# Output weights applied per head instead of through a combined weight, in an 8-core hybrid encoder layer

### What does this kernel compute?

```
xn    = rms_norm(x, g_pre_mix);  proj = xn @ w_in            # 1024 -> 1440 columns
x_lru, gate, c_q, c_kv, k_r = split(proj)
y_lru = rglru(conv(x_lru)) * gelu(gate)                      # 512 columns
q_lat, q_rope = from rms_norm(c_q) by w_uq and w_ukv[..., :64]
ckv   = rms_norm(c_kv);  krope = rope(k_r)
o_lat = softmax((q_lat ckv^T + q_rope krope^T) * scale) ckv  # 8 heads x 128
w_uv  = w_ukv[..., 64:]                                      # 128 -> 64 per head
o_mla = einsum('bthr,rhv->bthv', o_lat, w_uv)                # 8 x 64 = 512 columns
mix   = concat([y_lru, o_mla]) @ w_out                       # 1024 -> 1024
x     = x + rms_norm(mix, g_post_mix)
x     = x + rms_norm(square(relu(rms_norm(x, g_pre_mlp) @ w_up)) @ w_down, g_post_mlp)
```

### What was edited?

W_comb is gone. The part w_uv of w_ukv is copied to bf16 once (`W_uv`), and each mix first forms o_mla (`v_mm`: four products of 256 columns, each with two heads' weights on two heads' o_lat; the matching 64 rows of each are kept by `omlaT_evict`, two copies on VectorE). Then the mix takes four products with each half of w_out. The output weights are loaded as f32 by SyncE's queue into the two staging buffers and rounded to bf16 on VectorE, one of 8 pieces in each set-up step; before, GpSimd's queue cast them in two loads. The set-up keeps 24 of 32 transposes and 16 of 32 products. A mix has 16 steps instead of 14, there are 8 set-up steps instead of 17, and PLAN is new throughout.

```diff
-NMIX = 14
-NCOMB = 17
+NMIX = 16
+NCOMB = 8
...
-    t.w_out_lru = sb("w_out_lru", [128, 4, D], BF16)
-    t.W_comb = sb("W_comb", [128, 8, D], BF16)
+    t.w_out_bf = sb("w_out_bf", [128, 8, D], BF16)
...
+    def v_mm(m):
+
+        pe.wait_ge(s["s_olat"], m + 4)
+        take(0, "s_omla", m + 1)
+        take(1, "s_omla", m + 1)
+        for c in range(4):
+            ins = pe.matmul(t.mm[:, c * 256:(c + 1) * 256], t.W_uv[:, c, :], t.olatT[:, 2 * c:2 * c + 2, :].rearrange("p h t -> p (h t)"),
+                            start=True, stop=True)
+        ins.then_inc(s["s_vmm"], 1)
+
     def mix_mm(m):
         pe.wait_ge(s["s_y"], m + 1)
-        pe.wait_ge(s["s_olat"], m + 4)
+        pe.wait_ge(s["s_omla"], m + 1)
...
             for ct in range(4):
-                pe.matmul(mk[:, :], t.y_lruT[m % 2][:, ct, :], t.w_out_lru[:, ct, dh * 512:(dh + 1) * 512], start=ct == 0, stop=False)
-            for h in range(8):
-                ins = pe.matmul(mk[:, :], t.olatT[:, h, :], t.W_comb[:, h, dh * 512:(dh + 1) * 512], start=False, stop=h == 7)
+                pe.matmul(mk[:, :], t.y_lruT[m % 2][:, ct, :], t.w_out_bf[:, ct, dh * 512:(dh + 1) * 512], start=ct == 0, stop=False)
+            for c in range(4):
+                ins = pe.matmul(mk[:, :], t.omlaT[:, c, :], t.w_out_bf[:, 4 + c, dh * 512:(dh + 1) * 512], start=False, stop=c == 3)
             ins.then_inc(s["s_mix"], 1)
...
     def comb(i):
-        if i % 2 == 1:
-            dve.wait_ge(s["s_prod"], 16 + i)
-            dve.tensor_copy(t.W_comb[:, i // 2, 0:512], bank[F][:, :]).then_inc(s["s_prodc_dve"], 1)
+        dve.wait_ge(s[f"d_stg{i % 2}"], 16 * (4 + i // 2 + 1))
+        dve.tensor_copy(t.w_out_bf[:, i, :], t.stg_in[i % 2][:, 0:D]).then_inc(s["s_wout"], 1)
...
+    def omlaT_evict(m):
+
+        dve.wait_ge(s["s_vmm"], m + 1)
         dve.wait_ge(s["s_mix"], 2 * m)
-        dve.tensor_copy(t.olatT[:], bank_bf[M[0]][:, :].rearrange("p (h t) -> p h t", h=8)).then_inc(s["s_olat"], 1)
+        v = t.mm[:, :].rearrange("p (c h t) -> p c h t", c=4, h=2)
+        dve.tensor_copy(t.omlaT[0:64], v[0:64, :, 0, :])
+        dve.tensor_copy(t.omlaT[64:128], v[64:128, :, 1, :]).then_inc(s["s_omla"], 1)
...
-        pool.dma_start(out=t.wo_mla[:], in_=t.w_out[512:1024, :].rearrange("(h v) n -> v h n", v=64)).then_inc(s["d_wout"], 16)
         cache_load(2)
-        pool.dma_start(out=t.w_out_lru[:], in_=t.w_out[0:512, :].rearrange("(c p) n -> p c n", p=128)).then_inc(s["d_wout"], 16)
...
+    def w_out_load(i):
+
+        if i < 2:
+            sp.wait_ge(s["s_win"], 7 + i)
+        else:
+            sp.wait_ge(s["s_wout"], i - 1)
+        sp.dma_start(out=t.stg_in[i % 2][:, 0:D], in_=w_out_v[i]).then_inc(s[f"d_stg{i % 2}"], 16)
```

More of the change, by code:

```diff
@@ L104 @@
 PLAN = (
[L105 to L129, removed]
@@ L130 @@
-    "fwffwff",
-    "mwmwwmwmwwwmmwwwwwwwmwwwmmmmwwmmmwwwwwwwwwwwwwwwwwwwwwwwwwwwwwwwwwwwwwwwwwwwwwwwwwwwwww",
+    "aaaaaaaaaaaaaaaaaaaaaafaaaffbbcaffffaaffffbfcbbcfbbbffaafafabffaaacbffabffbbfaaabaabafaaafbffbfabafabcffcabafbbffaaaafbf"
+    "bfbababfcfaababffafbffbffbfabafaafaffbfabafffbffffbffcbffbffafffffafbafabfbffbfffffffbfafbabfambfaamafabaafaaffaaffffffb"
+    "faafmf",
+    "mmmffbaammmfbmffammaamammf",
+    "fmfmmmfammmbfmbammfmmmabmmbmbmfwfwabwbawbwaaabwbfaawabwaaaabfbwabawwbaf",
+    "baaawabammwfammwmfmaawmawmmfwwbwwbmbwbwfwbwbmbfwwwwfawbwaawawmamawwbwawbbwwfmfbbbwwawwfbaafwawwbwwwfmmawwafaabawaff",
@@ new lines @@
+    "amammffmmmaffbammmfbfffmmmffmmfmmafwabbwbfwabfbwbwaaabbbwaaawbffwabaababbfwaaf",
+    "bwaawaawabawffbwmbfawfmwfbfwwbwwfbwwbmmfbwwabafmmwwwwmbammwwabmbwwfaabfbwwwwaawaammwawwfaafawbwabawwmmwawwbawmmwfwfafffa"
+    "ffwaff",
+    "amfmffmfmfmamaaffmmmbbffffmmmbbmabfbbfmfmfmaabwabbfawabaawaabffawbfafbwbaafwawffbawffwabaf",
+    "wamamwfmmfbwfmawmffwfmmwffwffwmwawabmwbwbbwffmwbwaffbwwwbwafwbmbaafbawmwwawwwawwwafambfmmbwwaaffbwawwwfwabbabfwwwaaffwwa"
+    "ffaffafwf",
+    "ammfffmfmfmfaaafmfmmffmfbfffmmbmmamffffmfmafbbwffbwfbbwbafwbbfbaawaaaawfafwabbaffwabbfwfbafwaabwfbaawf",
@@ new lines @@
+    "aafmfwfmmwmamafbmwfmmmmfwaffbwwabwfbwwfbfwbfwffwfabfwawwwabfwafwmwbwafawfawffwwawffbwbwafbaawbfbfwmawwffambmwwwawabwmfmw"
+    "wfafffaffawaff",
+    "fmfmfmmffmfffamammffmmbffffbmffmffafmmfmmffbbwffbwaffbffbawfbfawafbwafaaaffwabaabfafwbffwababfwbaawabffbawaf",
+    "afmwffmwmmffawffwfamwbbmffwwbbwwwwbbbfbafwwmwwbamffawmwmbfmwbwwbfaabfwffwbawafawfwaffwmfwwafawmafafbwwwfwffafbawwffwfwwm"
+    "ffaawfbfaaffaffffwammff",
+    "fmffffmmffmmmfabaffammfafmafffmbfmaaaffmfmffmfmmffbbwbffwfbfbwfbfwfaaaffawaafbfwfabbawffwbafbfwbafabwfafwbaffwafbbwfafbw"
@@ new lines @@
+    "bfbf",
+    "fwmmfmmfbwffwbwffwbffwfwwbffmffmwbfafwmbwawmmabfmwfwwffmwfawabffwabafwmawwfaaaafwwaamfwfwfbwffwwwmffbwfwabffaafwfwffwffa"
+    "wawffaaffmfffffbmfafwf",
+    "amffffmmffmmmfffabafabmmffmffmffmffmbmffmbfafbmffmwfbfafbwffabwfaffbawffbwfbfwffbbaffwfafwffawfbafaawbffwafbaafwffaaffaa"
+    "ffafbf",
+    "amffwmffwffmffmwmffwffmmabbffwfwmfwmafwfwmfafwfamwffmwffbwmwwwbwbaffbbwwbffbbwmfaawfwbmffwfmafwffwwbfwfwffbawaaffwawffwf"
+    "bwaaabffwffafawbwfwfaaffbawfffaffwafaf",
+    "fmfmfmmffmfffmmbmfmmffbffmffmmfmfffmfmfbbwffbwffwfbfwffwffwffwffwffwbffwffbwffbwbffwffbwffwffwfbfwbwbwfwfbwbfwwfbfwffwww"
@@ L132 @@
+    "wffffwff",
+    "mmwwwwmwmwwwwmwmwmwwwwmmmmmmmwwmmwwwwwwwwwwwwwwwwwwwwwwwwwwwwwwwwwwwwwwwwwwwwwwwwwwwwwwww",
 )
@@ L257, in declare @@
     t.W_qr = sb("W_qr", [128, 2, 8, 32], BF16)
+    t.W_uv = sb("W_uv", [128, 4, 128], BF16)
     t.Wa_bd = sb("Wa_bd", [128, 4, 128], BF16)
@@ L316, in declare @@
     t.olatT = sb("olatT", [128, 8, 128], BF16)
+    t.omlaT = sb("omlaT", [128, 4, 128], BF16)
     oln_off = sb_ptr[0]
@@ L338, in declare @@
     t.ukT = sb("ukT", [64, 8, 128], BF16, a_s)
-    t.uvT = sb("uvT", [64, 8, 128], BF16, a_s)
-    t.wo_mla = sb("wo_mla", [64, 8, D], BF16, a_s)
     t.ident_f = sb("ident_f", [128, 128], F32, a_s)
@@ L359 @@
 SEMS = [
-    "d_const", "d_gq", "d_gain", "d_pool_const", "d_wout", "d_stg0", "d_stg1", "d_ukv", "d_wup", "d_wdn", "d_x0", "d_x1", "d_tabr0", "d_tabr1",
+    "d_const", "d_gq", "d_gain", "d_pool_const", "d_stg0", "d_stg1", "d_ukv", "d_wup", "d_wdn", "d_x0", "d_x1", "d_tabr0", "d_tabr1",
     "d_x1r", "d_wr0", "d_wr1", "d_wr2", "d_kvout0", "d_kvout1", "d_krout0", "d_krout1", "d_y0", "d_y1",
@@ L364 @@
     "d_V0", "d_V1", "d_V2", "d_kc0", "d_kc1", "d_kc2",
-    "s_memset", "s_win", "s_tr", "s_trc", "s_prod", "s_prodc_dve", "s_prodc_act", "s_wqr", "s_lam", "s_sp", "s_gms",
+    "s_memset", "s_win", "s_tr", "s_trc", "s_prod", "s_prodc_act", "s_wqr", "s_wout", "s_lam", "s_sp", "s_gms",
     "s_xs", "s_trx", "s_xnT",
@@ L375 @@
     "s_S", "s_P", "s_PV", "s_on", "s_olt", "s_olat",
-    "s_mix", "s_mixstat", "s_mixn", "s_x1", "s_x1stat", "s_xs2", "s_x2t", "s_xn2T",
+    "s_vmm", "s_omla", "s_mix", "s_mixstat", "s_mixn", "s_x1", "s_x1stat", "s_xs2", "s_x2t", "s_xn2T",
     "s_up", "s_rl", "s_hid", "s_wd", "s_ffcp", "s_ffsq", "s_ffsum", "s_ffstat", "s_yt",
@@ L421, in setup_over @@
     eng.wait_ge(s["s_wqr"], 1)
-    eng.wait_ge(s["s_prod"], 32)
-    eng.wait_ge(s["s_tr"], 32)
+    eng.wait_ge(s["s_wout"], 8)
+    eng.wait_ge(s["s_prod"], 16)
+    eng.wait_ge(s["s_tr"], 24)
     eng.wait_ge(s["s_sp"], 1)
@@ L453, in start @@
         jobs = [uq4[:, c, h, 0:64] for c in range(2) for h in range(8)]
-        for h in range(8):
-            jobs += [ukv3[:, h, 0:64], ukv3[:, h, 64:128]]
+        jobs += [ukv3[:, h, 0:64] for h in range(8)]
         for src in jobs:
@@ L460, in start @@
             n += 1
-        pe.wait_ge(s["s_trc"], 32)
+        pe.wait_ge(s["s_trc"], 24)
         n = 0
@@ L473, in comb @@
     def comb(i):
[L475 to L481, removed]
+        pass
     def norm_tr(i, b):
@@ L572, in out_tr @@
         ins.then_inc(s["s_olt"], 1)
+    def v_mm(m):
[6 more added lines that the diff above has]
+        ins.then_inc(s["s_vmm"], 1)
     def mix_mm(m):
         pe.wait_ge(s["s_y"], m + 1)
-        pe.wait_ge(s["s_olat"], m + 4)
+        pe.wait_ge(s["s_omla"], m + 1)
         if m == 0:
-            pe.wait_ge(s["s_prodc_dve"], 8)
-            pe.wait_ge(s["s_prodc_act"], 24)
+            pe.wait_ge(s["s_wout"], 8)
         for dh in range(2):
@@ L641, in mix @@
         elif k == 4:
+            v_mm(j)
+        elif k == 6:
             mix_mm(j)
-        elif k == 12:
+        elif k == 14:
             mix_tr(j)
@@ L671, in fg @@
                 pe.wait_ge(s["s_on"], p + 4)
-                if p == 0:
-                    pe.wait_ge(s["s_prodc_act"], 24)
             pe.wait_ge(s["s_P"], u + 1)
@@ L748, in ff @@
                     pe.wait_ge(s["s_ffcp"], 4 * k)
-                else:
-                    pe.wait_ge(s["s_prodc_dve"], 8)
             elif k < LAST:
@@ L803, in start @@
         act.activation(t.lam_e[:], t.lam_e[:], AF.Ln, bias=t.onecol).then_inc(s["s_lam"], 1)
-        for n in range(32):
+        for n in range(24):
             act.wait_ge(s["s_tr"], n + 1)
```

(39 more changed lines are left out.)

### Where does the old version spend its time?

How to read it: one execution, slowest core, us unless ns; L and a number is a source line. 1 busy time by engine, 2 the same in 40 slices (tenths; PEclk the granted TensorE clock), 3 DMA queues, 4 the chain that set the end, 5 groups by cost and what they waited for, 6 DMA issues and landing times.

```text
span 1470.1 us, 34982 instructions; the slowest of 8 cores (1442.3 to 1470.1 us)
## 1 busy us (share of the span) xinstructions
PE 1283.2 (87%) x11792; PEld 974.2 (66%) x11792; DVE 602.2 (41%) x1267; ACT 859.0 (58%) x1846; POOL 232.7 (16%) x253
## 2 busy tenths in 40 slices
PE   3557877279989999999999999999999999999977
PEld 1445555167757767786878687868776777757756
DVE  3414245323564463457334534361434434251212
ACT  3436675153666557566656766677576766666512
POOL 2112211032003103100310031003100130003103
PEclk9768998689999999999999999999999999999989
DMA  8999999977736654563565245525443353318796
GB/s 219 147 82 113 106 127 131 155 166 197 217 104 177 202 180 123 172 205 103 150 180 171 102 145 164 172 93 152 154 135 119 101 150 116 121 58 264 188 270 211
DMA packets 99994, 225.69 MB, mean 154 GB/s; under 512 B 40560, under 2 KB 47344, under 8 KB 99824
## 3 DMA queue, kind: packets, MB, share of 16 engines
q1 hardware_dynamic: 73904, 199.16, 46.0%
q0 software_dynamic: 25920, 24.30, 16.1%
HBM read 235.99 MB, written 28.52 MB: 180 GB/s over the span
## 4 chain that ended last, share of the span: by engine, by line
PE 72%; DMA 14%; ACT 5%; issue 4%; DVE 3%; SPq 1%; POOL 0%; ACTq 0%; DVEq 0%; POOLq 0%
PE bank L759 15%; PE bank L778 14%; PE bank L660 7%; PE bank L678 7%; PE bank L661 7%; DMA wr<-wff_bf 7%; DMA V<-cckv 4%; PE bankM L585 4%; PE bankM L516 4%; PE bankM L583 2%; PE bankM L529 2%; DMA stg_in<-w_in 2%; PE bankM L497 1%; PE bankM L551 1%; PE bank L708 1%
## 5 line engine op out<-in xcount | busy, mean ns | idle before, releaser
L1004 ACT ACTIVATE PT<-bank 128x512 bf16<-128x512 f32 x576 | 335.0, 596 | 133.9 <-PE bank L661 98.7
L759 PE MATMUL bank<-xn2T,wr 128*128 128x256 bf16 x2048 | 249.7, 276 | 23.6 <-DMA wr<-wff_bf 14.5
L1491 POOL TENSOR_TENSOR hid<-rl 128x512 bf16<-128x512 f32 (+1 forms) x144 | 150.7, 1048 | 749.4 <-ACT rl L1043 539.0
L778 PE MATMUL bank<-wr,hid 128*128 128x256 bf16 x2072 | 252.4, 274 | 15.5 <-DMA wr<-wff_bf 13.5
L678 PEld LDWEIGHTS bank<-V,PT 128*128 128x128 bf16 x2176 | 166.3, 98 | 123.8 <-issue 7.6
L759 PEld LDWEIGHTS bank<-xn2T,wr 128*128 128x128 bf16 x2048 | 196.8, 99 | 54.9 <-issue 29.6
L778 PEld LDWEIGHTS bank<-wr,hid 128*128 128x128 bf16 x2072 | 197.8, 98 | 42.0 <-issue 18.7
L660 PE MATMUL bank<-qlatT,KT 128*128 128x512 bf16 x544 | 206.8, 380 | 15.0 <-ACT PT L1004 8.9
L678 PE MATMUL bank<-V,PT 128*128 128x129 bf16 x2176 | 210.8, 220 | 3.1 <-ACT PT L1004 2.9
L661 PE MATMUL bank<-qrT,krT 128*128 128x512 bf16 x544 | 206.8, 380 | 0.0
L1043 ACT ACTIVATE rl<-bank 128x512 f32<-128x512 f32 x128 | 76.6, 598 | 132.1 <-PE bank L759 131.7
(11 more groups left out here) (188 smaller groups left out, 1803.2 us busy)
## 6 DMA issues: line engine op xcount, KB each, us to landing
wr<-wff_bf SPq DMA_DIRECT2D x259, 512.0 KB, 4.2
x_in<-xp_all SPq DMA_DIRECT2D x33, 512.0 KB, 4.6
wff_bf<-w_ffn POOLq DMA_DIRECT2D x16, 1024.0 KB, 18.6
wt<-wff_bf SPq DMA_DIRECT2D x29, 512.0 KB, 9.2
x<-xp_all SPq DMA_DIRECT2D x16, 512.0 KB, 5.0
y_own<-ff_sb SPq DMA_DIRECT2D x16, 512.0 KB, 3.1
stg_in<-w_in SPq DMA_DIRECT2D x8, 720.0 KB, 5.5
V<-cckv POOLq DMA_DIRECT2D x16, 256.0 KB, 10.0
```

Of the source, the lines that this page charges most:

```text
L759: ins = pe.matmul(out[:, f2 * n:(f2 + 1) * n], w[:, ch, f2 * 128:(f2 + 1) * 128], t.xn2T[:, ch, 0:n], start=ch == 0, stop=ch == 7)
L778: ins = pe.matmul(out[:, tt * 256:(tt + 1) * 256], t.hid[:, fc, tt * 128:(tt + 1) * 128], w[:, fc % 8, :], start=fc == 0 and tt == 0, stop ...
L1004: act.activation(t.PT[u % 3][:, 0:n], src, AF.Exp, scale=ATTN_SCALE).then_inc(s["s_P"], 1)
L1491: pool.tensor_tensor(t.hid[:, 2 * i:2 * i + 2, 0:n], r, r, ALU.mult).then_inc(s["s_hid"], 1)
```

### How fast was the old version?

| | |
|---|---|
| time, median of 3 (lowest to highest) | 1472.35 us (1465.58 to 1477.08) |
| profiled execution: time, span | 1471.6 us, 1470.1 us |
| span of the 8 cores | 1442.3 to 1470.1 us |
| TensorE busy | 1283.2 us, 87% |
| ScalarE busy | 859.0 us, 58% |
| VectorE busy | 602.2 us, 41% |
| GpSimd busy | 232.7 us, 16% |
| mean granted TensorE clock, slowest core | 0.955 |

### What was predicted before the run?

Transfers were taken to bound the kernel early, TensorE from about 370 us; 1472 - 21 (work) + 2 (uncovered evictions) - 6 (earlier start) = 1447 us, 8 times in 10 between 1427 and 1463 us.

### Faster or slower?

Faster: a run takes 1.1% less time than it did.

| | before | changed |
|---|---|---|
| time, median (lowest to highest) | 1470.61 us (1465.58 to 1477.08), 4 runs | 1452.45 us (1448.83 to 1589.64), 4 runs |
| ratio to before | | 0.9886, 95% interval 0.9847 to 0.9925 |
| profiled execution: time, span | 1471.6 us, 1470.1 us | 1448.83 us, 1447.0 us |
| TensorE busy | 1283.2 us, 87% | 1246.7 us, 86% |
| VectorE busy | 602.2 us, 41% | 635.9 us, 44% |

The changed kernel is 18 us faster; 25 were forecast, and the range of 1427 to 1463 us holds the time.

What follows compares the result with a forecast made beforehand.

Steps and rivals of the forecast that it cites:

- The work: Mix products on TensorE: 1.74 us per output half becomes 0.86, four new products added; saves 1.25 us a block, 21 us.
- The start: First 300 us: cache loads no longer queue behind output weights on GpSimd's queue, feed-forward casts start sooner; 6 us saved together.
- New waits: Two more VectorE evictions a block, between new products and mix; 2 us added for places where other work doesn't cover them.
- if the new table leaves no holes: From about 370 us on: condition under which TensorE time taken out of a block comes off the end.
- The rival forecast: New table and longer chain leave TensorE waiting 1.5 us a block, 25 us, no start gain; about 1476 us, no separate chance.

### Why was the prediction right in its sum, and wrong in its terms?

The main cause of the gain is less work on TensorE where TensorE is the limit. A mix had 24 products of 512 columns and now has 16 and four of 256. With six of the 24 products left out of the old kernel and nothing else changed, the kernel took 1454.88 us instead of 1472.07 (ratio 0.9885); the whole change measures 0.9886, and 0.9849 on a second chip. The prediction was 1447 us; 1452.45 us was measured. The sum took 21 us of TensorE work off, added 2 us for new waits, and took 6 us off for an earlier start.

- **The work, 21 us.** The cost of a product was right: the four products of a half take 0.86 us, 3.44 us a block where 5.2 stood. That all of it comes off the end is borne out within the noise. Six products of a block are 1.30 us, 22 us over 17 blocks, and leaving them out of the old kernel gave 17 us (11 to 23 by the interval). One reason for less than 22 can be named: two of the 17 mixes (2.6 us) come before the first up product (feed-forward), whose start did not move (290.1 us against 289.0).
- **The start, 6 us.** The prediction had cache loads and feed-forward casts leave GpSimd's queue sooner once the output weights are off it. The mechanism was right, its size probably too small. With the two loads of output weights put back on GpSimd's queue, and the roundings taken off VectorE, the changed kernel took 1462.83 us, ratio 0.9939 (0.9914 to 0.9964). That is 8 us over its first timing (0.9886, up to 0.9925, so the intervals overlap) and 13 us over its second, on another chip (0.9849, up to 0.9874, so clear of the other interval). It is not a matter of how much is moved: SyncE's queue writes twice the bytes for these weights. With them on GpSimd's queue TensorE waited 10.72 us for the third cache piece, the next one landed after 33.74 us, and the first cast of feed-forward weights went out at 89.77 instead of 77.43 us. The first up product started at 284.5 us with them there and at 270.6 us without (289.0 in the kernel before), so a start sooner by 13.9 us was worth 8 to 13. "DMA: Bandwidth & Descriptors" of the Trainium skill says under "Issuing engines are not separate DMA queues" that all transfers run on the same 16 engines, whichever engine started them, and that issuing from several saves only the time of the issues, here 0.77 and 0.76 us. The runs measured 8 to 13 us, and the measurement decides; the queue moved from also carried the transfers that TensorE waited for.
- **New waits, 2 us.** As waits for the new evictions the size was nearly right: TensorE waits for them 3.1 us in the whole run (mean of the eight cores), 2.1 of it before 370 us, where transfers are the limit. Without the two evictions the kernel took 1441.91 us where the changed one took 1440.56, so no cost of them can be measured. The 669 ns that the prediction gave a copy of 128 x 512 is the mean of two shapes; most of these copies take 692, which changes nothing in the sum. The cover is owed to the new order: in the old order, with the new steps next to each other, the changed kernel took 1490.38 us, and TensorE waited 41.7 us for the evictions (mean of the cores).
- **What the sum had no term for: the price of the new order itself.** The prediction let all the work come off the end "if the new table leaves no holes" and counted 2 us for uncovered evictions alone. The new order put on the old kernel, with nothing else changed, made it 15 us slower (1486.85 us, ratio 1.0104). From there the new work, with the output weights still on GpSimd's queue, takes 24 us off (1462.83 us, ratio 0.9939; 17 to 31 us by the intervals), and the move to SyncE's queue 8 more (1452.45 us, ratio 0.9886). So the steps are +15, -24 and -8, which make the 17 us measured by the ratio. The 24 also hold what the shorter set-up is worth, which was not measured alone. From 370 us on TensorE's waits grew from 40.5 to 46.2 us by the order alone, and they are 43.6 us in the changed kernel (means of the cores). In both, the wait for t_i, a tile of the recurrence from ScalarE, is about 4 us longer than the 1.4 us of before. This shows a part of the 15 us; the rest stays open.

That the total came within 6 us of the forecast is in part luck: a cost of some 15 us that had no term stands against 32 us of gains where 27 were counted, and the intervals are too wide to say how much of the surplus each gain gave.

The rival forecast was 1476 us: waits of 1.5 us a block in the longer chain, and nothing gained at the start. Such waits are real in the old order (1.82 us ahead of one mix), where the kernel took 1490.38 us; the new order keeps them away.

### What carries over to other kernels?

Work taken off an engine pays from where that engine is the limit: count the blocks that come before that apart. A load that nobody needs soon still costs what it delays in its queue: look what stands behind it before counting bytes. A step that is split in two with an eviction between them needs a gap in the order of work; in the old order this change was a loss of 1.5%. And a new order has a price of its own: put it on the old work first, and give it a term in the sum.

### What did the runs show of the hardware that was not expected?

- A queue matters more than its bytes: 2 MB as bf16 on GpSimd's queue replaced by 4 MB of f32 on SyncE's started the feed-forward 13.9 us sooner (270.6 against 284.5 us, mean of the cores). In the first 300 us the DMA engines were busy 97.3% with the weights on SyncE's queue and 91.3% with them on GpSimd's (slowest cores), and they moved 44.29 and 40.64 MB.
- VectorE's evictions of 64 partitions by 512 f32 values from PSUM took 0.68 and 0.69 us, those of 128 partitions 0.69 (median): half the partitions saved nothing.
- VectorE's load was free here: 24 us less of it (612.2 against 636.5 us busy) did not change the time (ratios 0.9857 and 0.9849).
- The kernel before took 1472.07 us on one chip and 1462.11 on another, 0.7%, half of what the change is worth; each ratio here is to the kernel before on the same chip.
